# Start-up, convolution seam, 64-token down products and HGRN's output product of a hybrid encoder layer reordered

**Trace summary.** The page is one execution under the profiler, slowest core; times in us unless marked ns, Lnnn a source line. Parts: engine busy times, 40 slices in busy tenths (PEclk is TensorE's granted clock), DMA queues, the critical chain, the costliest instruction groups (busy, mean ns, idle before and its releaser), DMA issues.

```text
span 1613.4 us, 26718 instructions; the slowest of 8 cores (1602.4 to 1613.4 us)
## 1 busy us (share of the span) xinstructions
PE 1512.4 (94%) x9288; PEld 801.5 (50%) x9428; DVE 827.3 (51%) x1277; ACT 542.7 (34%) x1068; POOL 191.5 (12%) x309
## 2 busy tenths in 40 slices
PE   4899999999999989889999989988999999999996
PEld 3454454544554556654445445554454545444543
DVE  2453433454446654546667556674543434544457
ACT  3431111111112342467767556463421111111133
POOL 2221000000000221211111121012210000000012
PEclk9899999999999999989999989999999999999998
DMA  9946024326142586264223340054031100540014
GB/s 184 201 78 98 14 48 84 54 51 105 27 66 105 152 161 171 56 122 123 105 105 145 135 127 1 14 80 72 8 61 32 26 14 1 79 79 1 1 53 164
DMA packets 81875, 129.22 MB, mean 80 GB/s; under 512 B 15675, under 2 KB 53435, under 8 KB 80721
## 3 DMA queue, kind: packets, MB, share of 16 engines
q0 software_dynamic: 47248, 52.58, 22.1%
q1 hardware_dynamic: 34497, 74.93, 13.5%
HBM read 143.84 MB, written 34.00 MB: 110 GB/s over the span
## 4 chain that ended last, share of the span: by engine, by line
PE 84%; DVE 5%; issue 4%; ACT 3%; DMA 2%; SPq 1%; POOL 1%; DVEq 0%; POOLq 0%; ACTq 0%
PE ps_ta L768 10%; PE ps_td L780 9%; PE ps_tb L768 9%; PE ps_tc L780 9%; PE ps_tg L801 6%; PE ps_tf L801 6%; PE ps_te L801 6%; PE ps_tT L728 2%; DMA sb_xres<-x_in 2%; PE ps_ta L975 1%; PE ps_tc L1078 1%; PE ps_tc L1188 1%; PE ps_tb L1078 1%; PE ps_tc L985 1%; PE ps_tb L985 1%
## 5 line engine op out<-in xcount | busy, mean ns | idle before, releaser
L1330 ACT ACTIVATE sb_sg_f<-ps_ta 128x512 f32<-128x512 f32 (+2 forms) x110 | 57.4, 522 | 400.1 <-PE ps_ta L768 396.6
L1670 DVE TENSOR_TENSOR sb_hT_f<-sb_sg_f,ps_tc 128x512 bf16<-128x512 f32 (+2 forms) x110 | 65.4, 594 | 238.7 <-PE ps_tc L780 216.3
L1670 DVE TENSOR_TENSOR sb_hT_f<-sb_sg_f,ps_td 128x512 bf16<-128x512 f32 (+2 forms) x110 | 65.3, 594 | 223.9 <-PE ps_td L780 222.8
L768 PE MATMUL ps_ta<-sb_xnT_f,sb_wg_f 128*128 128x512 bf16 (+2 forms) x856 | 172.1, 342 | 5.5 <-ACT sb_xnT_f L1281 3.0
L780 PE MATMUL ps_td<-sb_xnT_f,sb_wu_f 128*128 128x512 bf16 (+2 forms) x859 | 173.9, 343 | 0.7
L780 PE MATMUL ps_tc<-sb_xnT_f,sb_wu_f 128*128 128x512 bf16 (+2 forms) x865 | 173.1, 342 | 0.7 <-DVE sb_hT_f L1670 0.4
L768 PE MATMUL ps_tb<-sb_xnT_f,sb_wg_f 128*128 128x512 bf16 (+2 forms) x857 | 172.4, 341 | 0.8
L1330 ACT ACTIVATE sb_sg_f<-ps_tb 128x512 f32<-128x512 f32 (+2 forms) x110 | 57.4, 522 | 219.4 <-PE ps_tb L768 216.2
L801 PE MATMUL ps_tg<-sb_wd_f,sb_hT_f 128*128 128x512 bf16 (+1 forms) x485 | 126.9, 379 | 3.0 <-DVE sb_xres L1710 2.1
L801 PE MATMUL ps_tf<-sb_wd_f,sb_hT_f 128*128 128x512 bf16 (+1 forms) x489 | 127.8, 379 | 1.4 <-DVE sb_xres L1710 0.3
L801 PE MATMUL ps_te<-sb_wd_f,sb_hT_f 128*128 128x512 bf16 (+1 forms) x488 | 127.6, 379 | 1.6 <-DVE sb_xres L1710 0.6
(11 more groups left out here) (301 smaller groups left out, 2003.5 us busy)
## 6 DMA issues: line engine op xcount, KB each, us to landing
sb_xres<-x1d SPq DMA_DIRECT2D x16, 512.0 KB, 3.2
y_out<-sb_yb SPq DMA_DIRECT2D x16, 512.0 KB, 2.7
x2d<-sb_xres SPq DMA_DIRECT2D x14, 512.0 KB, 2.6
x1d<-sb_xres SPq DMA_DIRECT2D x3, 2048.0 KB, 6.6
sb_xres<-x2d SPq DMA_DIRECT2D x3, 2048.0 KB, 9.3
sb_wd_f<-w1d POOLq DMA_DIRECT2D x5, 1024.0 KB, 11.3
sb_wd_f<-w2d POOLq DMA_DIRECT2D x5, 1024.0 KB, 8.3
sb_xres<-x_in SPq DMA_DIRECT2D x8, 512.0 KB, 10.4
```

The source lines that it names most:

```text
L768: mm = e.matmul(pg[u % 2][:, 0:n], lhsT=wgs[s][:, k, fi * 128:(fi + 1) * 128], rhs=xnT[b][:, k, :], start=(k == 0), stop=(k == KC - 1))
L1330: e.activation(out=sg[u % 2][:, 0:n], in_=pg[u % 2][:, 0:n], func=AF.Silu).then_inc(s_sg, 1)
L1670: e.tensor_tensor(out=hT[i % 2][:, fi, 0:n], in0=sg[u % 2][:, 0:n], in1=pu[u % 2][:, 0:n], op=ALU.mult).then_inc(s_h, 1)
```

**Starting point.**

| | before |
|---|---|
| time, median of 3 runs | 1614.13 us (1613.61 to 1614.2) |
| profiled execution: time, span of its slowest core | 1614.98 us, 1613.4 us |
| spans of the 8 cores in it | 1602.4 to 1613.4 us, granted clock 0.981 to 0.988 |
| TensorE matmul busy | 1512.4 us, 94% of the span |
| VectorE, ScalarE, GpSimd busy | 827.3, 542.7, 191.5 us (51%, 34%, 12%) |
| chain that ended last | TensorE 84%, VectorE 5%, issue 4%, ScalarE 3%, DMA 2% |

**Computes.**

```
x += 1/2 * SwiGLU_1(RMSNorm(x))                 # 1024 -> 2816 -> 1024
z  = RMSNorm(x) @ W_in                          # split: conv value, conv gate, q, f, v, g
conv group  (512 ch): u = val * sigmoid(gate) -> causal depthwise conv, width 31 -> LayerNorm -> swish
HGRN group (4 heads of 128), chunks of 64 tokens:
    a = tril(q_dec @ k_dec^T);  o = a @ v + q_dec @ s0;  s1 = s0 * exp(g_last) + k_end^T @ v
    o = rms_norm(o) * silu(g)
x += concat(conv group, HGRN group) @ W_out
x += MemCrossAttn(RMSNorm(x))                   # 4 heads, 256 memory tokens
x += 1/2 * SwiGLU_2(RMSNorm(x))
y  = RMSNorm(x)
```

**Modification.** Four places change.

- Start: GpSimd issues all weight transfers of the first group at once. TensorE runs 120 and 40 dummy 128x128 products on the identity ahead of the first two transposes (`warm`). The second token block's first two hidden chunks are multiplied in halves of 256 tokens (`halves`), the first half before its last two tiles are transposed.
- Seam: the products of HGRN slots -4 to -2 are interleaved with the convolution units and the `y_T` of blocks 2 to 4; LayerNorm's statistics are taken per quarter of the channels as each quarter arrives (`ln_part`), and its scaling moves into the slots on VectorE. GpSimd's and ScalarE's orders follow.
- Down products of the 64-token tile: the two halves of the output columns go to the two 64-partition halves of one PSUM bank, alternating, in place of one after the other into two banks.
- HGRN's `h_o`: first the four 128-wide products of the heads, then the eight 64-wide ones.

```diff
...

+        WARM = (120, 40)
         KVS = {7: 0, 8: 1, 9: 2, 10: 3, 12: 4, 13: 5, 14: 6, 15: 7, 16: 8, 17: 9, 19: 10, 20: 11, 22: 12, 23: 13}
...
             v1 = ffn_views(w1g, w1u, w1d)
-            ffn_first(0, v1, 0)
-            rstds(NBF1, 0, 3)
-            ffn_first(0, v1, 1)
-            rstds(NBF1, 3, 4)
-            w.wait_ge(l_wg[0], 16)
-            ffn_first(0, v1, 2)
-            rstds(NBF1, 4, 8)
+            for part in range(3):
+                ffn_first(0, v1, part)
+            rstds(NBF1, 0, 8)
             w.wait_ge(l_x[2], 16)
...
                     k_w = 16 * (3 * p + gi // 2 + 1)
-                    w.wait_ge(s_xTc, nb + FT[b][-1] + 1)
-                    for fi in range(2 if p == 0 and i == 0 else 0, gf):
+                    if p == 1 or i >= 2:
+                        w.wait_ge(s_xTc, nb + FT[b][-1] + 1)
+                    if p == 0 and i == 1:
+                        halves(1, 0, 0)
+                        norm_T(nb + 6)
+                        halves(1, 1, 0)
+                        norm_T(nb + 7)
+                        halves(1, 0, 1)
+                        halves(1, 1, 1)
+                    for fi in range(2 if p == 0 and i < 2 else 0, gf):
                         u = p * UA + U[i] + fi
...
                         mm.then_inc(s_pg, 1)
+                        if p == 0 and i == 1 and fi == 2:
+                            norm_T(nb + nxt[0])
                         if fi == 3 and len(nxt) >= 3:
-                            j = 1 if p == 0 and i == 0 else 2
+                            j = 0 if p == 0 and i == 0 else 2
                             norm_T(nb + nxt[j], rows_of(nxt[j]))
...
                         mm.then_inc(s_pu, 1)
-                        for j in ((), (0,), (1,), (3,))[fi] if p == 1 or i > 0 else ((), (), (0,), (2, 3))[fi]:
+                        for j in ((), (0,), (1,), (3,))[fi] if p == 1 or i > 1 else ((), (), (), (1,))[fi] if i == 0 else ((), (), (1,), (3,))[fi]:
                             if j < len(nxt):
...
                     for ti, t in enumerate(FT[b]):
-                        rows = rows_of(t)
-                        for dh in range(2):
+                        if t == 16:
                             w.wait_ge(s_xa, d - 2)
                             for fi in range(gf):
-                                mm = e.matmul(pd[d % 3][0:rows, :], lhsT=hT[i % 2][:, fi, ti * 128:ti * 128 + rows],
+                                for dh in range(2):
+                                    mm = e.matmul(pd[d % 3][dh * 64:dh * 64 + 64, :], lhsT=hT[i % 2][:, fi, ti * 128:ti * 128 + 64],
+                                                  rhs=wds[s][:, fi, dh * 512:(dh + 1) * 512], start=(fi == 0), stop=(fi == gf - 1))
+                                    if fi == gf - 1:
+                                        mm.then_inc(s_pd, 1)
+                            continue
+                        for dh in range(2):
+                            w.wait_ge(s_xa, d - 1 if gi >= 1 and b == 0 and ti == 0 and dh == 1 else d - 2)
+                            for fi in range(gf):
+                                mm = e.matmul(pd[d % 3][:, :], lhsT=hT[i % 2][:, fi, ti * 128:ti * 128 + 128],
                                               rhs=wds[s][:, fi, dh * 512:(dh + 1) * 512], start=(fi == 0), stop=(fi == gf - 1))
                             mm.then_inc(s_pd, 1)
                             d += 1

-                def start_up():
-                    for h in range(2):
-                        c = 256 * h
-                        for t in (2 * h, 2 * h + 1):
-                            norm_T(NBF1 + t)
-                        w.wait_ge(s_xTc, 2 * h + 2)
-                        for fi in range(2):
-                            w.wait_ge(l_wga, 16)
-                            for k in range(KC):
-                                mm = e.matmul(pg[fi][:, c:c + 256], lhsT=wgs[0][:, k, fi * 128:(fi + 1) * 128],
-                                              rhs=xnT[0][:, k, c:c + 256], start=(k == 0), stop=(k == KC - 1))
-                            if h == 1:
-                                mm.then_inc(s_pg, 1)
-                            w.wait_ge(l_wua, 16)
-                            for k in range(KC):
-                                mm = e.matmul(pu[fi][:, c:c + 256], lhsT=wus[0][:, k, fi * 128:(fi + 1) * 128],
-                                              rhs=xnT[0][:, k, c:c + 256], start=(k == 0), stop=(k == KC - 1))
-                            if h == 1:
-                                mm.then_inc(s_pu, 1)
+                def halves(i, fi, h):
+                    u = U[i] + fi
+                    c = 256 * h
+                    w.wait_ge(s_xTc, nb + 4 * i + 2 * h + 2)
+                    w.wait_ge(l_wga, 16)
+                    w.wait_ge(s_sg, u - 1)
+                    for k in range(KC):
+                        mm = e.matmul(pg[fi][:, c:c + 256], lhsT=wgs[0][:, k, fi * 128:(fi + 1) * 128],
+                                      rhs=xnT[i][:, k, c:c + 256], start=(k == 0), stop=(k == KC - 1))
+                    if h == 1:
+                        mm.then_inc(s_pg, 1)
+                    w.wait_ge(l_wua, 16)
+                    w.wait_ge(s_h, u - 1)
+                    for k in range(KC):
+                        mm = e.matmul(pu[fi][:, c:c + 256], lhsT=wus[0][:, k, fi * 128:(fi + 1) * 128],
+                                      rhs=xnT[i][:, k, c:c + 256], start=(k == 0), stop=(k == KC - 1))
+                    if h == 1:
+                        mm.then_inc(s_pu, 1)
+
+                def warm(n):
+                    w.wait_ge(s_idb, 1)
+                    for k in range(n):
+                        e.matmul(B7[:, 0:128], lhsT=idb[:], rhs=idb[:], start=True, stop=True)

                 if p == 0:
-                    start_up()
+                    warm(WARM[0])
+                    norm_T(nb)
+                    warm(WARM[1])
+                    norm_T(nb + 1)
+                    for fi in range(2):
+                        halves(0, fi, 0)
+                    norm_T(nb + 2)
+                    norm_T(nb + 3)
+                    for fi in range(2):
+                        halves(0, fi, 1)
                 gate_up(0)
...
                     e.matmul(B7[0:rows, h * 128:(h + 1) * 128], lhsT=ATm[t % 2][0:rows, h, 0:rows],
-                             rhs=vtm[t % 4][0:rows, h * 128:(h + 1) * 128], start=True, stop=False)
+                             rhs=vtm[t % 4][0:rows, h * 128:(h + 1) * 128], start=(h == 0), stop=False)
+                for h in range(4):
                     for c in range(2):
                         mm = e.matmul(B7[c * cl:(c + 1) * cl, h * 128:(h + 1) * 128],
                                       lhsT=qd[b % 2][:, h, lo + c * cl:lo + (c + 1) * cl], rhs=Sc[c][:, h, :],
-                                      start=False, stop=True)
+                                      start=False, stop=(h == 3))
                 mm.then_inc(s_o, 1)
...
             h_slot(-5)
-            for j in range(4):
-                conv_unit(3, j)
-                y_T(2, j)
+            conv_unit(3, 0)
+            conv_unit(3, 1)
             h_slot(-4)
+            y_T(2, 0)
+            conv_unit(3, 2)
+            y_T(2, 1)
+            conv_unit(3, 3)
+            y_T(2, 2)
+            h_tokens("v", 2, 0)
+            h_tokens("g", 3, 0)
+            y_T(2, 3)
+            h_head("q", 0, 4)
+            h_head("f", 1, 4)
             conv_unit(4, 0)
+            conv_unit(4, 1)
             y_T(3, 0)
-            conv_unit(4, 1)
+            conv_unit(4, 2)
             y_T(3, 1)
-            conv_unit(4, 2)
+            conv_unit(4, 3)
+            y_T(3, 2)
             conv_out(0)
-            y_T(3, 2)
-            conv_unit(4, 3)
+            h_tokens("v", 2, 1)
+            h_tokens("g", 3, 1)
             y_T(3, 3)
-            h_slot(-3)
+            conv_out(1)
+            h_head("q", 0, 5)
+            h_head("f", 1, 5)
             y_T_sample()
-            conv_out(1)
-            h_slot(-2)
             conv_out(2)
...
                         e.activation(out=sg[u % 2][:, 0:n], in_=pg[u % 2][:, 0:n], func=AF.Silu).then_inc(s_sg, 1)
-                        for j in ((0, 1), (2, 3), (), ())[fi] if p == 1 or i > 0 else ((), (0, 1), (2, 3), ())[fi]:
+                        for j in ((0, 1), (2, 3), (), ())[fi] if p == 1 or i > 0 else ((), (0, 1), (2,), ())[fi]:
                             if j < len(nxt):
                                 sq(nxt[j])
-                        for j in ((), (0,), (1,), (2, 3))[fi] if p == 1 or i > 0 else ((), (), (0,), (1, 2, 3))[fi]:
+                        if p == 0 and i == 0 and fi == 3:
+                            cp(4)
+                            cp(5)
+                            sq(7)
+                            cp(6)
+                            cp(7)
```

(71 more changed lines are left out.)

**Effect.** Faster: a run takes 0.86% less time than it did.

| | before | after |
|---|---|---|
| time, median | 1613.87 us (4 runs) | 1599.47 us (3 runs; 1600.97 with a fourth, of 1788.99) |
| ratio to before | | 0.9914 (95% interval 0.9900 to 0.9928), some 14 us |
| span of the slowest core in the profile | 1613.4 us | 1597.5 us |
| first product of the convolution's projections | 549.1 us | 539.8 us (9.3 earlier) |
| first transpose of the first HGRN tile | 719.4 us | 715.2 us (4.2 earlier) |

The four moments are read from the timelines of the slowest core (the first product recorded before in the second SwiGLU is the second of its eight, at 1109.33, so 0.22 is taken off). The slowest core is core 6 before and core 4 after. By differences: the start and the first SwiGLU gave 9.3 us, the seam **lost** 5.1, the HGRN and attention stretch gave 7.0, the second SwiGLU 4.7.

What follows compares the result with a forecast made beforehand. TensorE was taken to bound the kernel nearly everywhere, 94% busy. Start 6, seam 12, HGRN's o 7 and down halves 6 us sum to 31 us, giving 1583 us, within 1571 to 1600.

Steps and rivals of the forecast that it cites:

- start: Block 1's start: half blocks need two tiles, so products fill TensorE's gap, with the clock warmed earlier; 6 us gain.
- seam: Convolution's seam: projections go where TensorE idled for LayerNorm; 15.1 us idle, some 6 us lost to clock; 12 us gain.
- HGRN's o: HGRN's o: six of eight width changes go, about 0.55 us in 17 tiles; 9 us, of which 7 reach the end.
- 64-token down products: Down products of the 64-token tile: pairing should halve about 19 us, less width changes; 7 us, discounted to 6.
- strongest on the other side: Counter-effects at the start, in the seam and in the pairs, giving about 1622 us; chance of slower 0.06.
- The input rows: Start: weights sent at once crowd out the input rows; part of the about 1622 us case, no size of its own.
- The dummy products: Start: 160 dummy products hold back the first transposes; part of the about 1622 us case, no size of its own.
- the finer statistics: Seam: finer LayerNorm statistics delay VectorE; part of the about 1622 us case, no size of its own.
- the pairs: 64-token down products: pairs do not overlap; part of the about 1622 us case, no size of its own.

**Why the prediction was wrong.**

**Main cause.** The forecast was 1583 us, 31 us faster, within 1571 to 1600. What came is some 14 us, ratio 0.9914 (0.9900 to 0.9928): the right sign, but less than half of the amount and at the upper edge of the range. The whole shortfall lies in the convolution's seam. The change moves GpSimd's last fold of a gain into W_out to the end of its list. SyncE waits for this fold before it issues three 512 KB loads and, after them on the same queue, four small tables and the store of the convolution's state; the same fold also stands ahead of 4 MB of wq and wo on GpSimd's queue. So the loads and wq are issued within 0.2 us of one another, and the 60 KB store at the end of SyncE's queue lands 19.0 us after its issue. There is one buffer for that state, ScalarE waits 24.6 and 3.7 us to write it again, and TensorE 21.5 and 5.4 us behind ScalarE. With nothing but this fold moved back up, the kernel took 1579.78 us, ratio 0.9782 (0.9767 to 0.9797), inside the forecast's range.

**The four terms**, each as predicted and as measured (gains, in us):

| term | predicted | measured, slowest core | median of the eight cores |
|---|---|---|---|
| start | 6 | 4.6 | 2.3 |
| seam | 12 | -5.1 | -6.1 |
| HGRN's o | 7 | 7.0 | 7.0 (9.4 with the old seam) |
| 64-token down products | 6 | 9.4 | 9.4 |

The second SwiGLU alone gained 4.7 us. The first has the same down products, and its share is taken to be the same 4.7; the start is what then remains of the gain up to the seam. The three terms other than the seam add up to 19 us in the forecast; the kernel with them and the old seam took 1594.08 us, ratio 0.9873 (0.9856 to 0.9889), some 20 us. That the sums agree is in part luck, since the start came out lower than forecast and the down products higher.

**The step that failed** is the seam's term: the new order puts projections where TensorE stood idle for LayerNorm, and that was to give 12 us. As a reading of LayerNorm it was right: waits for it fell from 12.5 us to 2.6. By 687.3 us TensorE had finished the convolution units, their transposes and the projections of three HGRN slots, work that before ended at 718 us; 9.3 us of that are the earlier start. With the fold alone moved back, the seam was, by the median of the eight cores, 10.3 us shorter than before and some 12 shorter than in its old order with the other parts changed: the forecast amount was there to be had. The mistake was to price the seam by what TensorE waited for before, and to look at the other engines' new orders only for VectorE's statistics. The store of the convolution's state had cost TensorE 0.9 us before, and no term stood for what the new orders would put ahead of it: the state was ready 18 us earlier by the clock and the fold was not, so that the loads, the tables, the store and wq, which had been issued over 18 us, were issued within 5.

Of the effects that the forecast named as strongest on the other side, none makes the shortfall. The input rows did come later: the second tile of the second token block was taken up at 40.84 us, after a wait of 2.10 us for its transfer, where before it was taken up at 36.41 without one. The dummy products held the first transposes back by 0.4 us (12.65 in place of 12.28). The waits for LayerNorm fell in spite of the finer statistics, and the pairs did overlap.

**What makes the store slow** was taken apart:

- Traffic alone does not: stores issued in the middle of wq's and wo's traffic, with nothing ahead of them on their queue, landed in 4.7 to 8.1 us on the slowest cores of five kernels. In the kernel before, without that traffic, the first store took 2.9 us.
- The order in the queue alone does not: with loads and tables ahead of the store as in the change, but wq and wo held back, the store landed in 4.2 us on the slowest core, and the ratio was 0.9837 (0.9820 to 0.9853).
- Loads and traffic without the tables between them do part: with the fold early, the tables ahead of the loads, the three loads right ahead of the store and wq issued 1.5 us behind it, the store landed in 9.1 us and ScalarE waited 9.9 us in all (1584.03 us).
- All of it gives 19.0 us. The four tables, 32 KB each in rows of 256 B, are a large part: behind the loads and beside wq they took, from the issue of each to its landing,

```profile
L455 SPq DMA_DIRECT2D sb_rstS<-rst x4: 333/460/1654, 685.5 to 688.1; - x4
...
DMA to landing us min/median/max: 13.9/16.4/19.2
```

 and with the fold early, ahead of wq and with the loads long landed, the same four took

```profile
L455 SPq DMA_DIRECT2D sb_rstS<-rst x4: 333/427/432, 682.6 to 683.9; - x4
...
DMA to landing us min/median/max: 3.0/3.1/3.1
```

 Behind the loads but without wq they took 4.5 to 5.0 us. With the tables put behind the stores the first wait of ScalarE fell from 21.1 to 24.6 us on the eight cores to 9.5 to 14.9 (1591.8 and 1594.1 us, two runs).

The Trainium skill, "DMA: Bandwidth & Descriptors", section "Queues, rings and completion order", states that a DMA engine takes the descriptors of one ring in order and goes round the queues that have work, a packet at a time. The traces agree as far as they go: what stood behind loads and many short rows on one queue, beside wq and wo on another, took 19.0 us, and 4.7 to 8.1 us beside them with nothing ahead. The order of single packets was not looked at.

**Smaller points.** The forecast cut the saving of the 64-token pairs from 9.5 to 6 us, for changes of width and for doubt that they overlap; eight 64-token products went from about 1.85 us to 0.99, which is the whole of it. The start was over-sized: the third hidden chunk of the second token block began 5.2 us earlier on the slowest core, not 6, with the input rows late as said above. By the median of the cores the start gave 2.3 us; the slowest core before was one of those that left the first SwiGLU last. HGRN's o was under-sized at 0.55 us a tile: it gave 0.68, 11.5 us in 17 tiles. That 7.0 reached the end of the HGRN and attention stretch, as forecast, is in part luck: TensorE's other waits in the HGRN slots grew from 3.5 to 5.7 us, the first slot lost 1.5 us at the lower clock that the stall had left, and the attention part took 0.7 us more.

What stays open: the wait of 5.9 us for the third copy of the state that is left with the fold early, and how much of the 19.0 us each of loads, tables and traffic makes by itself on the slowest core.

**What to carry to other kernels.**

When a list of one engine is reordered, follow every semaphore that a moved item raises to the queue that waits for it, and ask what that queue now issues late, behind what, and beside which other transfer. An item that stays at its time by the clock can still become late, when the work that follows it moves ahead. A small store that guards a single buffer belongs ahead of bulk loads and of tables with short rows on its queue; a second buffer might serve as well, which was not tried here. A measured idle time says what filling it can gain at most, and not what it will: what removes one wait can expose, or create, the next.

**What the runs showed of the hardware.**

- A change between 128-wide and 64-wide products cost TensorE about 0.11 us, by estimate: six of eight went from a tile of HGRN's o, and 0.68 us with them (1.34 to 0.66). The Trainium skill, "TensorEngine Tiling (Array Packing)", section "Key Properties", states that a change of tiling mode drains the engine, without a figure.
- Products with a 64-wide stationary side and 512 columns each, alternating between the two 64-partition halves of one PSUM bank, ran side by side: eight in 0.99 us, where four of full width took 0.86.
- While TensorE stood still in the seam, its granted clock fell to 0.50, the lower level; the first eight projections afterwards took 3.05 us, where eight such products at the upper level take 1.89 (first row: 10 us in which all busy times are 0, then granted clock, DMA share, GB/s):

```profile
695.00:705.00 10.00, 0.00 (x0) 0.00 (x0) 0.00 (x0) 0.00 (x0) 0.00 (x0) 0.50 1.07 179
...
715.98 3.05 PE L1005 MATMUL ps_tb<-sb_xres,sb_xgH 128*128 128x512 bf16 x8
```
